# High and low token parts as one 512-column operand in the MLP and feed-forward up projections, with VectorE adding the halves of the bank

**Trace summary.** One profiled execution on the slowest core, in us unless ns is written; L12 is line 12 of the kernel. 1 busy time (PEld: TensorE's weight loads), 2 busy tenths in 40 slices (PEclk: granted clock), 3 DMA queues, 4 the chain that ended last, 5 costly groups with the idle time before them and its releaser, 6 DMA issues.

```text
span 2279.4 us, 33795 instructions
## 1 busy us (share of the span) xinstructions
PE 2163.3 (95%) x14753; PEld 1991.5 (87%) x14759; DVE 1394.7 (61%) x1477; ACT 1095.3 (48%) x1254; POOL 140.3 (6%) x82
## 2 busy tenths in 40 slices
PE   7998999999999999999999889997889999999998
PEld 6988899899889999988998879997679989988997
DVE  5856677675667666555655676555546557465654
ACT  4565555546545543444544654443335434354443
POOL 1000010020001003100000100000000003000000
PEclk9999999999999999999999999998899999999999
DMA  7423555563345555554555545563325565445553
GB/s 234 158 93 130 166 185 194 166 199 93 111 167 174 187 166 194 163 167 160 191 185 185 188 131 185 185 205 114 111 94 184 187 202 184 163 154 178 185 185 130
DMA packets 273292, 378.10 MB, mean 166 GB/s; under 512 B 13957, under 2 KB 236410, under 8 KB 273146
## 3 DMA queue, kind: packets, MB, share of 16 engines
q1 hardware_dynamic: 272236, 374.57, 50.3%
q10 hardware_dynamic: 910, 1.38, 0.2%
HBM read 374.87 MB, written 1.05 MB: 165 GB/s over the span
## 4 chain that ended last, share of the span: by engine, by line
PE 80%; DVE 7%; ACT 4%; DMA 3%; DVEq 2%; issue 1%; PEld 1%; SPq 1%; POOL 0%; ACTq 0%; PEldq 0%; POOLq 0%
PE bank L676 51%; PE acc L676 27%; DVE slot_lo L1612 3%; PE bank L674 2%; DVEq L1607 2%; ACT slot_hi L1242 1%; DMA slot<-in_w_in 1%; PEld bank L676 1%; DMA slot<-in_lru_w_in 1%; ACT arena L1237 1%; SPq L551 0%; DVE arena L2168 0%; DVE split L1645 0%; ACT split L1270 0%; DVE arena L1951 0%
## 5 line engine op out<-in xcount | busy, mean ns | idle before, releaser
L1612 DVE TENSOR_TENSOR slot_lo<-slot,slot_hi 128x2048 fp32r<-128x2048 f32 (+1 forms) x344 | 807.0, 2351 | 436.7 <-ACT slot_hi L1242 435.7
L676 PE MATMUL bank<-split,slot_hi 128*128 128x256 f32 x5496 | 1008.5, 286 | 15.3 <-ACT arena L1237 5.6
L676 PEld LDWEIGHTS bank<-split,slot_hi 128*128 128x128 f32 x5496 | 869.0, 193 | 29.5 <-issue 10.7
L1242 ACT ACTIVATE slot_hi<-slot 128x2048 fp32r<-128x2048 f32 (+1 forms) x344 | 653.0, 1902 | 303.4 <-DMA slot<-in_mlp_w 145.5
L676 PE MATMUL bank<-split,slot_lo 128*128 128x256 f32 x2748 | 781.1, 284 | 0.0
L676 PE MATMUL acc<-slot_hi,split 128*128 128x512 f32 x1904 | 610.4, 393 | 16.7 <-DVE split L2207 8.3
L676 PEld LDWEIGHTS bank<-split,slot_lo 128*128 128x128 f32 x2748 | 530.9, 193 | 0.0
L676 PEld LDWEIGHTS acc<-slot_hi,split 128*128 128x128 f32 x1904 | 359.8, 189 | 95.8 <-issue 8.5
L676 PE MATMUL acc<-slot_lo,split 128*128 128x512 f32 x952 | 373.1, 392 | 0.0
L676 PE MATMUL bank<-slot_hi,split 128*128 128x256 f32 (+1 forms) x1648 | 309.1, 287 | 20.6 <-DVE split L1645 11.7
L1237 ACT ACTIVATE arena<-bank 128x512 f32<-128x512 f32 (+1 forms) x194 | 108.8, 574 | 391.3 <-PE bank L676 359.8
(11 more groups left out here) (194 smaller groups left out, 1038.5 us busy)
## 6 DMA issues: line engine op xcount, KB each, us to landing
slot<-in_mlp_w SPq DMA_DIRECT2D x128, 1024.0 KB, 5.4
slot<-in_ret_w_in SPq DMA_DIRECT2D x48, 1024.0 KB, 5.2
slot<-in_w_up SPq DMA_DIRECT2D x44, 1024.0 KB, 5.1
slot<-in_w_in SPq DMA_DIRECT2D x42, 1024.0 KB, 5.3
slot<-in_w_down SPq DMA_DIRECT2D x22, 1024.0 KB, 5.0
slot<-in_ret_w_o SPq DMA_DIRECT2D x16, 1024.0 KB, 5.1
slot<-in_lru_w_in SPq DMA_DIRECT2D x10, 1024.0 KB, 8.1
slot<-in_w_out SPq DMA_DIRECT2D x8, 1024.0 KB, 6.1
```

The lines of the kernel that those rows point to most:

```text
L676: i = nc.tensor.matmul(o, w, m, start=start, stop=stop)
L1242: A(whi[u.r][:, 0:u.cols], raw[u.r][:, 0:u.cols], ACT.Copy).then_inc(slot_hi[u.r], 1)
L1612: TTO(wlo[u.r][:, 0:u.cols], raw[u.r][:, 0:u.cols], f32(whi[u.r][:, 0:u.cols]), ALU.subtract)\
```

**Starting point.**

| | us |
|---|---|
| time, median of 3 (lowest, highest) | 2285.95 (2278.98, 2294.7) |
| profiled execution, its own time | 2281.16 |
| span of the profile | 2279.4 |
| TensorE matmul (PE) busy | 2163.3 (95%) |
| TensorE weight load (PEld) busy | 1991.5 (87%) |
| VectorE (DVE) busy | 1394.7 (61%) |
| ScalarE (ACT) busy | 1095.3 (48%) |
| GpSimd (POOL) busy | 140.3 (6%) |
| mean granted TensorE clock | 0.984 of full speed |
| chain that ended last | PE 80%, DVE 7%, ACT 4%, DMA 3% |

**Task.**

```python
# first block, for each of 2 layers; D = 1024, D_FF = 2816
h = rms_norm(x, mlp_norm[i])
u = causal_depthwise_conv(h @ w_up[i], conv_w[i], conv_b[i])     # 3 taps over tokens
gate_u, val_u = jnp.split(u, 2, axis=-1)
x = x + (jax.nn.silu(gate_u) * val_u) @ w_down[i]
...
# second block, for each of 4 layers; D_FF_2 = 4096
def sq_relu_mlp(x, w1, w2):
    return jnp.square(jax.nn.relu(x @ w1)) @ w2
h = layer_norm(ALPHA * h + mix, ln_g[i, 0], ln_b[i, 0])
h = layer_norm(ALPHA * h + sq_relu_mlp(h, mlp_w1[i], mlp_w2[i]), ln_g[i, 1], ln_b[i, 1])
```

**Change tried.** In the up projections of the MLPs (tiles 2 to 15 of each) and the feed-forwards (tiles 1 to 10 of both halves) `two_sums` replaces `two_tiles`. The weight-high tile is multiplied once, by the high and the low token parts side by side as one operand of 512 columns (two runs of 256), into a whole bank; the weight-low tile is then multiplied by the high token part into the first half of that bank. A slot thus takes two banks instead of one, and 16 matmuls of 512 columns and 16 of 256 instead of 48 of 256. The sum of the bank's two halves is formed by VectorE (`RED`, a reduction over a strided view of PSUM) into SBUF. In the MLP the ReLU moves from ScalarE into VectorE's squaring instruction; in the feed-forward ScalarE's scaling and VectorE's two taps read the sum in SBUF, and new semaphores (`summed`, `conv_done`) order them. In the feed-forward the sum stands ahead of the weight split in VectorE's order.

```diff
@@ -217,10 +217,10 @@
         his.take(f"hidb{L}", 0)
         for n in range(1, 11):
             slot(f"up{L}", [(n, 0), (n, 1)])
-            bank(f"up{L}", [(n, 0)])
+            bank(f"up{L}", [(n, 0, j) for j in range(2)])
             if n == 1:
                 bank(f"up{L}", [(0, 1)])
-            bank(f"up{L}", [(n, 1)])
+            bank(f"up{L}", [(n, 1, j) for j in range(2)])
             if n < 9:
                 slot(f"down{L}", [n])
             his.take(f"hidb{L}", n)
@@ -236,7 +236,7 @@
         his.take(f"hid{n}", 0)
         for s in range(2, 16):
             slot(f"w1_{n}", [s])
-            bank(f"w1_{n}", [s])
+            bank(f"w1_{n}", [(s, j) for j in range(2)])
             if s == 2:
                 bank(f"w1_{n}", [1])
             if s < 15:
@@ -410,6 +410,7 @@
         cgv = area(0, 4, 2, S)
         sgl = area(2048, 4, S)
         hq = area(4096, 3, 2, S)
+        whole = area(5632, 2, 2, S)
 
         rq = area(0, 8, S)
         rk = area(2048, 8, S)
@@ -445,6 +446,7 @@
                     for k, c in ((i, at), (j, jat))]
 
         hT = parts(0, 0, 0, 2048, DT, S)
+        hTs = spl[0][:, :].rearrange("p (i k s) -> p i k s", i=2, s=S)
         yT1 = parts(1, 0, 1, 2048, DT, S)
         mrgs = parts(0, 0, 0, 2048, DT, S)
         hid = parts(1, 0, 1, 1536, 3, 2, S)
@@ -466,7 +468,7 @@
         names = ("ident_loaded loaded gain_loaded pos_loaded x_loaded0 x_loaded1 rows_loaded grows_loaded tok_loaded zeroed angles_ready softplus_in softplus_exp lam_in lam_exp "
                  "x_squared var_ready std_ready xn_ready qk_squared qk_var qk_std c_scaled roped_ab roped_c "
                  "scores_max probs diff_ready yc_var yc_std yc_ready branches_added merge_added merged acc_full x_ready x_halves "
-                 "conv_scaled silu_done hid_ready hid_used relu_done rot_out gn_var gn_std "
+                 "conv_scaled conv_done summed silu_done hid_ready hid_used relu_done rot_out gn_var gn_std "
                  "ry_ready lru_nl lru_exp lru_ratio lru_root lru_gated lru_product lru_y mcT_ready ckv_squared ckv_var ckv_std cn_ready "
                  "mla_max mla_probs tab_full tab_free hi_out product_ready ln_mean ln_std ln_scaled trig_ready out_ready stored").split()
         V = {n: sem(n) for n in names}
@@ -771,6 +773,19 @@
                     for k in range(DT):
                         product(o[:, j * S:(j + 1) * S], lambda i: w[i][:, k, j * P:(j + 1) * P],
                                 lambda i: h[i][:, k, :], k == 0, k == DT - 1, end if (j, k) == (1, DT - 1) else None)
+
+            def two_sums(u, bs):
+
+                arrived(u)
+                w = wide(u.r)
+                for j in range(2):
+                    o, end = open_bank(bs[j])
+                    for k in range(DT):
+                        mm(o[:, :].rearrange("p (i s) -> p i s", i=2), w[0][:, k, j * P:(j + 1) * P], hTs[:, :, k, :],
+                           k == 0, False)
+                        mm(o[:, 0:S], w[1][:, k, j * P:(j + 1) * P], hT[0][:, k, :], False, k == DT - 1,
+                           end if k == DT - 1 else None)
+                freed(u)
 
             def two_tiles(u, b):
                 arrived(u)
@@ -1007,10 +1022,10 @@
                 open_acc()
                 turned_back(0, banks[f"uph{L}", 0], banks[f"up{L}", (0, 0)])
                 for s in range(1, 11):
-                    two_tiles(slots[f"up{L}", (s, 0)], banks[f"up{L}", (s, 0)])
+                    two_sums(slots[f"up{L}", (s, 0)], [banks[f"up{L}", (s, 0, j)] for j in range(2)])
                     if s == 1:
                         turned_back(1, banks[f"uph{L}", 1], banks[f"up{L}", (0, 1)])
-                    two_tiles(slots[f"up{L}", (s, 1)], banks[f"up{L}", (s, 1)])
+                    two_sums(slots[f"up{L}", (s, 1)], [banks[f"up{L}", (s, 1, j)] for j in range(2)])
                     if s < 9:
                         down(f"down{L}", s, L * 11)
                 down_tail(f"down{L}", 11, L * 11, x_turned if L else rms_turned("n11", 2))
@@ -1020,7 +1035,7 @@
                 open_acc()
                 turned_back(0, banks[f"w1h_{n}", 0], banks[f"w1_{n}", 0])
                 for s in range(2, 16):
-                    two_tiles(slots[f"w1_{n}", s], banks[f"w1_{n}", s])
+                    two_sums(slots[f"w1_{n}", s], [banks[f"w1_{n}", (s, j)] for j in range(2)])
                     if s == 2:
                         turned_back(1, banks[f"w1h_{n}", 1], banks[f"w1_{n}", 1])
                     if s < 15:
@@ -1400,15 +1415,19 @@
 
                     for gv in range(2):
                         weights.ahead(slots[f"up{L}", (s, gv)])
-                        u = banks[f"up{L}", (s, gv)]
-                        full(act, u)
+                        if s:
+                            act.wait_ge(V["summed"], L * 20 + 2 * (s - 1) + gv + 1)
+                        else:
+                            u = banks[f"up{L}", (s, gv)]
+                            full(act, u)
                         for j in range(2):
                             f = gv * FFT + 2 * s + j
-                            i = A(cgv[:, 2 * (s % 2) + j, gv, :], bank[u.r][:, j * S:(j + 1) * S], ACT.Identity,
+                            i = A(cgv[:, 2 * (s % 2) + j, gv, :], whole[:, gv, j, :] if s else
+                                  bank[u.r][:, j * S:(j + 1) * S], ACT.Identity,
                                   scale=par[:, L, PF_CW + 4 * FFT + f:PF_CW + 4 * FFT + f + 1], bias=par[:, L, PF_CB + f:PF_CB + f + 1])
                         i.then_inc(V["conv_scaled"], 1)
                         if gv:
-                            evacuated(act, banks[f"up{L}", (s, 0)])
+                            act.wait_ge(V["conv_done"], 2 * n + 1)
                             A(sgl[:, 2 * (s % 2):2 * (s % 2) + 2, :], cgv[:, 2 * (s % 2):2 * (s % 2) + 2, 0, :],
                               ACT.Silu).then_inc(V["silu_done"], 1)
                     if 0 < s < 9:
@@ -1445,13 +1464,14 @@
 
 
                     weights.ahead(slots[w1, s])
-                    u = banks[w1, s]
-                    full(act, u)
+                    if s < 2:
+                        u = banks[w1, s]
+                        full(act, u)
+                        copy(hq[:, s % 3, :, :], bank[u.r][:, :].rearrange("p (a s) -> p a s", s=S), u, func=ACT.Relu)
+                    if s > 1:
+                        weights.ahead(slots[w2, s - 1])
                     if s > 2:
                         act.wait_ge(V["hid_used"], 1 + 16 + 13 * (n // 16) + s - 2)
-                    copy(hq[:, s % 3, :, :], bank[u.r][:, :].rearrange("p (a s) -> p a s", s=S), u, func=ACT.Relu)
-                    if s > 1:
-                        weights.ahead(slots[w2, s - 1])
                     act.wait_ge(V["product_ready"], 22 + n + 1)
                     A(hid[0][:, s % 3, :, :], hq[:, s % 3, :, :], ACT.Copy).then_inc(V["hi_out"], 1)
 
@@ -1941,19 +1961,28 @@
                 def step(s, n):
 
                     for gv in range(2):
+                        if s:
+                            for j in range(2):
+                                u = banks[f"up{L}", (s, gv, j)]
+                                full(dve, u)
+                                last = RED(whole[:, gv, j, :], bank[u.r][:, :].rearrange("p (i s) -> p s i", i=2), AX, ALU.add)
+                                last.then_inc(bank_read[u.r], 1)
+                            dve.drain().then_inc(V["summed"], 1)
                         weights.ahead(slots[f"up{L}", (s, gv)])
-                        u = banks[f"up{L}", (s, gv)]
                         dve.wait_ge(V["conv_scaled"], n * 2 + (gv + 1))
                         for sh in (1, 2):
                             for j in range(2):
                                 y = cgv[:, 2 * (s % 2) + j, gv, sh:S]
                                 f = gv * FFT + 2 * s + j
-                                i = STT(out=y, in0=bank[u.r][:, j * S:(j + 1) * S - sh],
+                                i = STT(out=y, in0=whole[:, gv, j, 0:S - sh] if s else
+                                        bank[banks[f"up{L}", (s, gv)].r][:, j * S:(j + 1) * S - sh],
                                         scalar=par[:, L, PF_CW + (2 - sh) * 2 * FFT + f:PF_CW + (2 - sh) * 2 * FFT + f + 1], in1=y,
                                         op0=ALU.mult, op1=ALU.add)
                             if sh == 1:
                                 d()
-                        i.then_inc(bank_read[u.r], 1)
+                        i.then_inc(V["conv_done"], 1)
+                        if s == 0:
+                            dve.drain().then_inc(bank_read[banks[f"up{L}", (s, gv)].r], 1)
                     if 0 < s < 9:
                         weights.ahead(slots[f"down{L}", s])
                     lo_hidden(his[f"hidb{L}", s], s % 3)
@@ -2000,9 +2029,17 @@
                 def step(s):
 
                     weights.ahead(slots[w1, s])
-                    evacuated(dve, banks[w1, s])
```

(13 more changed lines are left out.)

**Predicted.** TensorE was taken to bound the changed stretches; 1536 triples at 0.347 us instead of 0.360 save about 20 us, 12 in the MLPs and 8.5 in the feed-forwards. So 2285.95 - 20 = 2266 us, range 2254 to 2285.

**Effect.** About level: a run takes 0.31% more time than it did.

The kernel became slightly slower: 2292.68 us median (2286.11 to 2306.18) against 2288.1 for the kernel before, a ratio of 1.0031 with a 95% interval of 1.0018 to 1.0044. The forecast was 2266 us. The profiled execution of the changed kernel spans 2284.3 us, 4.9 more than the one of before.

A forecast was written before the change was run, and what follows sets the result against it.

The forecast's parts named there:

- VectorE's rise in the feed-forward: Feed-forward step: VectorE's use rises from 12.7 us of 17 to 15.5 of then 16.5, tight but covered by hidden-tile slack.
- Waits in the other stages stay: Outside the changed MLP and feed-forward stretches, waits were claimed to stay as before; no us were counted for them.
- the sum: Whole kernel: 2285.95 us less about 20 us saved on TensorE makes 2266 us.
- 0.347 us for a pair: Changed up projections: one 512-column and one 256-column matmul take 0.227 + 0.120, against 0.360 for three of 256.
- 12 us forecast for the MLPs: MLP up projections: the MLPs' share of the about 20 us saved on TensorE, with 8.5 in the feed-forwards.
- TensorE bounds the stretches: Changed stretches: TensorE was busy 120.00 of 120 us in the feed-forward and 149.01 of 150 in the MLP.
- The rival of the prediction: Feed-forward: VectorE's waits stay, its loop needs 17.9 us against 17.0, 20 steps lose 0.9 each; 2292 us, no separate chance.

**Why the prediction was wrong.**

**The main cause.** The change loses about 22 us at the two ends of the two feed-forwards (5.3 and 6.0 at the starts, 4.6 and 6.1 at the ends) and gains 3.5 in the feed-forward steps between and 4.3 in the MLPs. In two further kernels with the same ends, one with the 512 columns laid in one run and one with TensorE's order in a bank changed, the ends cost 21.7 and 22.2. At the start, a tile now needs two of four PSUM banks, and the bank that TensorE wants next is freed only by VectorE's sum, which waits in order behind the hidden tile of the step before: TensorE stands still 4.2 and 4.0 us. At the end, VectorE's round, longer by four sums (11.9 to 14.3 us), makes the last hidden tile late: 4.8 and 4.0 us. Behind each of the four waits the granted clock is at half for 3.2 to 6.8 us (20 us in all). With the old matmuls put back in feed-forward steps 1, 9 and 10 alone, three of the waits are under 1 us and one is 2.1, the clock stays at 1.00 there, the feed-forwards take what they took before, and the kernel takes 2283.31 us, 0.9982 of the kernel before, in place of 1.0031.

**The step that failed.** The prediction held VectorE's rise in the feed-forward to be harmless because "a hidden tile has nearly a step of slack, and ten steps are few". That is true of the steps between, where a down projection lies behind each pair of tiles (a step of 16.8 us). In the first step five banks are asked for, one more than there are, with no down projection ahead of the fifth; and from step 9 on none follows the tiles any more, so TensorE's step is 11.3 us (four banks of 2.82) against VectorE's 14.3. Few steps are enough, when each of the four ends costs 4.6 to 6.1 us. "Waits in the other stages stay" was true of the list of waits; the waits that came stand in the first and last steps of the feed-forward itself, which the sum put at nothing.

**The sum was also too large.** It took 0.347 us for a pair (one matmul of 512 columns, one of 256), from a matmul of each width among its own kind, and 1536 pairs, hence 20 us. A pair takes 0.353, so half of that, 0.0067 x 1536 = 10 us, was there to be had. Of the 12 us forecast for the MLPs 4.3 came: by the pair's time 0.0067 x 896 = 6.0 were to be had there, and TensorE waits 0.6 us for a sum at the start of each of the four. Laying the 512 columns in one run left the pair at 0.353; putting the eight wide matmuls of a bank before the eight narrow ones brought 0.2275 and 0.119 and 2286.7 us (0.9988). The Trainium skill's page "TensorE: Matmul & The Clock Gate", section "Back-to-back issue gap", gives the gap of an isolated matmul as its columns over 2.4 GHz plus about 2.5 ns; by it, an estimate, the saving would have been 1536 x 2.5 ns = 3.8 us. The traces differ: 512 columns take 0.227 and 256 take 0.120, about 13 ns above the columns.

**What was right.** TensorE bounds the stretches between the ends (120.00 of 120 us busy after too). A sum of a bank takes 0.69 us (0.7 was estimated). The MLPs gain: the change there alone gave 2276.74 us, 0.9953, of which 4.2 us are seen in the MLPs of the trace and the rest goes with a higher granted clock elsewhere. In the feed-forward steps between, VectorE had more room than the prediction gave it: 100.22 of 120 us busy is 14.0 of a step of 16.8, where the prediction had 15.5 of 16.5. The rival of the prediction, that VectorE's in-order round would exceed TensorE's in every step and end at 2292 us, did not come true, as the steps between gained 0.2 us each; that 2292.68 was measured is chance. Yet its engine and its order were the right ones to name, and in the steps without a down projection VectorE's round was the longer one. With the two sums of the first tile moved forward in VectorE's order, the wait for a bank fell from 4.2 to 1.5 us. The Trainium skill's page "TensorE: Matmul & The Clock Gate" says, in the section "Architectural detail: the array is 16× 32×32, not 1× 128×128", that VectorE and ScalarE take their instructions strictly first in, first out; that run agrees.

**What stays open.** The losses and gains named here add to +14 us, and the measured ratio to about +7 (4 to 10). The remainder lies in stages whose code is the same and whose half-clock stretches differ from kernel to kernel: in the attention of the third mixer the profiles show 27 to 34 us at half clock in all, but 55 us in two of them, those with the old matmuls at the ends and with the sums of one tile moved. Whether the edits bring these about, by shifting what follows, was not tried.

**What to carry to other kernels.**

Where one engine takes over work in a pipeline of in-order engines, price the first and the last steps by themselves: there the work that hides the latency is missing, and a round that fits in the steady step does not fit. When a tile needs more buffers of a ring, look up who frees each of them and what stands ahead of that in its order. A price from matmuls among their own kind need not hold when two widths take turns; put like beside like, and read the distance of starts again.

**What the runs showed of the hardware.**

Matmuls of 512 and 256 columns in turn start 0.353 us apart per pair, against 0.227 + 0.120 = 0.347 each among its own kind, and the layout of the wide operand (two runs or one) makes no difference. Idle time of 4 to 5 us on TensorE was followed, in all four places, by a stretch at the lower clock level (pairs 0.64 us apart in place of 0.35), which the kernel before did not have in these places; the waits of 1.5 us with the sums moved and of 2.1 us with the old matmuls were not.

VectorE's weight split and GpSimd's product in the feed-forward slow each other: the one that begins second takes longer, by about what is left of the first. First before, then after:

```profile
344.28 1.29 POOL L2322 TENSOR_TENSOR arena<-arena 128x512 f32<-128x512 f32 x1 [15.70 <-DVE arena L1951]
344.65 3.07 DVE L1612 TENSOR_TENSOR slot_lo<-slot,slot_hi 128x2048 fp32r<-128x2048 f32 x1 [0.50 <-ACT slot_hi L1242]
```

```profile
331.86 2.29 DVE L1632 TENSOR_TENSOR slot_lo<-slot,slot_hi 128x2048 fp32r<-128x2048 f32 x1
332.07 3.22 POOL L2359 TENSOR_TENSOR arena<-arena 128x512 f32<-128x512 f32 x1 [13.27 <-DVE arena L1977]
```

The product takes 1.3 us alone or begun first, and 3.2 begun second; the split takes 2.3 and 3.1. With the sums the product comes second in 16 of its 22 places, where it had done so in 4. In the steps between that cost TensorE nothing, and it is a part of why VectorE was less busy there than forecast.
